# Windowed attention: scores of two steps computed in one block of TensorE, in whole PSUM banks

### Which function is being tuned?

```python
DILATED_PATTERNS = ((128, 1), (512, 4), (2048, 16))
# per pattern: positions regrouped by residue mod d, then a banded window
s = jnp.einsum('bqhd,bkhd->bhqk', q_block, k_two_blocks) * (hd ** -0.5)   # 128 x 256
s = jnp.where(valid, s, -jnp.inf)
m = jnp.max(s, axis=-1); p = jnp.exp(s - m); den = jnp.sum(p, axis=-1)
o = jnp.einsum('bhqk,bkhd->bqhd', p, v_two_blocks)                        # 128 x 64
```

### What was edited?

In an even step, TensorE now does the scores of four units, those of this step and of the next; the odd step has no scores. The four units stand in the same four banks as before, two units side by side in each bank. `pe_score` and `dve_max` get other columns and other thresholds of their waits. The order on VectorE and ScalarE is unchanged.

```diff
-            for u in self.two(j):
-                self.pe_score(w, u)
+            if j % 2 == 0 and j < self.duos:
+                for u in (2 * j, 2 * j + 2, 2 * j + 1, 2 * j + 3):
+                    self.pe_score(w, u)
+
+    def score_place(self, u):
+        return self.s_banks[u % 2], u % 4 // 2 * 2 * P
...
     def pe_score(self, w, u):
-        lo, banks = self.lo(u), self.s_banks[u % 2]
+        lo, (banks, col) = self.lo(u), self.score_place(u)
-        w.wait_ge(self.maxed, u - 1)
+        w.wait_ge(self.maxed, u // 4 * 4 - 1 + u % 2)
...
-            end = w.e.matmul(banks[h][:, lo:2 * P], ...)
+            end = w.e.matmul(banks[h][:, col + lo:col + 2 * P], ...)
...
     def dve_max(self, w, u):
-        w.wait_ge(self.scored, u + 1)
+        w.wait_ge(self.scored, u // 4 * 4 + 2 * (u % 2) + 2)
```

More of the change, by code:

```diff
@@ L973, in pe_score @@
             own = slice(h * HD, (h + 1) * HD)
-            end = w.e.matmul(banks[h][:, lo:2 * P], q[own, at:at + P], k[own, at - P + lo:at + P], start=True, stop=True)
+            end = w.e.matmul(banks[h][:, col + lo:col + 2 * P], q[own, at:at + P], k[own, at - P + lo:at + P], start=True, stop=True)
         end.then_inc(self.scored.h, 1)
@@ L1070, in dve_max @@
     def dve_max(self, w, u):
-        sc, banks, row, lo, j = self.scores[u % 4], self.s_banks[u % 2], self.row(u), self.lo(u), u // 2
-        w.wait_ge(self.scored, u + 1)
+        sc, row, lo, j = self.scores[u % 4], self.row(u), self.lo(u), u // 2
+        banks, col = self.score_place(u)
+        w.wait_ge(self.scored, u // 4 * 4 + 2 * (u % 2) + 2)
         w.wait_ge(self.exped, u - 3)
@@ L1075, in dve_max @@
         for h in range(2):
-            end = w.e.tensor_tensor_reduce(sc[:, h, lo:], banks[h][:, lo:2 * P], self.band[:, lo:],
+            end = w.e.tensor_tensor_reduce(sc[:, h, lo:], banks[h][:, col + lo:col + 2 * P], self.band[:, lo:],
                                            1.0, 3e38, ALU.add, ALU.min, row[:, P + h:P + h + 1])
```

### What does the profiler show before the change?

How to read it: one execution, slowest core, us unless ns; L and a number is a source line. 1 busy time by engine, 2 the same in 40 slices (tenths; PEclk the granted TensorE clock), 3 DMA queues, 4 the chain that set the end, 5 groups by cost and what they waited for, 6 DMA issues and landing times.

```text
span 3488.1 us, 55863 instructions
## 1 busy us (share of the span) xinstructions
PE 3282.3 (94%) x21814; PEld 2766.8 (79%) x21814; DVE 1812.6 (52%) x4048; ACT 1335.1 (38%) x2935; POOL 976.7 (28%) x997
## 2 busy tenths in 40 slices
PE   8999999998999979799998999849999999999997
PEld 6877888776777758589855678739999999999997
DVE  3332233315888878532228944376555555565643
ACT  5112411115888822233226832214343334333331
POOL 4237422653221114233202224302211211122121
PEclk9999999998999989899999999859999999999999
DMA  6325323435444276332221133336666766666663
GB/s 185 94 85 182 118 82 100 142 106 168 133 135 123 79 265 237 119 122 74 73 94 43 50 110 115 116 105 194 212 206 208 213 204 214 205 206 217 204 209 95
DMA packets 430693, 509.33 MB, mean 146 GB/s; under 512 B 32860, under 2 KB 355260, under 8 KB 428510
## 3 DMA queue, kind: packets, MB, share of 16 engines
q1 hardware_dynamic: 416318, 452.79, 40.0%
q0 software_dynamic: 12928, 52.43, 5.7%
q10 hardware_dynamic: 1184, 0.53, 0.1%
HBM read 404.39 MB, written 101.28 MB: 145 GB/s over the span
## 4 chain that ended last, share of the span: by engine, by line
PE 85%; DVE 9%; DMA 2%; issue 2%; POOL 1%; SPq 1%; ACT 1%; POOLq 0%; DVEq 0%; ACTq 0%
PE bank L171 22%; PE bank L173 22%; PE bank L172 22%; PE bank L1002 3%; PE bank L974 3%; PE bank L985 3%; PE bank L1986 2%; DVE w_s L2285 2%; PE bank L1010 1%; DVE w_s L2298 1%; PE bank L2417 1%; PE bank L2714 1%; DVE hit L2838 1%; PE bank L444 1%; DVE w_st L2289 1%
## 5 line engine op out<-in xcount | busy, mean ns | idle before, releaser
L171 PE MATMUL bank<-w_hi,hT_hi 128*128 128x512 f32 x768 | 312.7, 407 | 4.9 <-DVE w_lo L594 4.4
L173 PE MATMUL bank<-w_hi,hT_lo 128*128 128x512 f32 x768 | 304.3, 396 | 0.0
L172 PE MATMUL bank<-w_lo,hT_hi 128*128 128x512 f32 x768 | 304.1, 396 | 0.0
L1035 ACT ACTIVATE probs<-scores,rows 128x256 f32<-128x256 f32 (+1 forms) x576 | 258.8, 451 | 70.5 <-DVE rows L1076 67.7
L2759 ACT ACTIVATE e_sil<-bank 128x256 f32<-128x256 f32 x128 | 49.0, 383 | 493.2 <-PE bank L173 493.2
L1076 DVE CUSTOM_DVE_ANT_0 scores<-bank,band 128x256 f32<-128x256 f32 (+1 forms) x576 | 176.9, 363 | 39.6 <-PE bank L974 39.2
L2806 DVE TENSOR_TENSOR e_hid<-e_sil,bank 128x256 f32<-128x256 f32 x128 | 53.4, 417 | 266.4 <-ACT e_sil L2759 266.4
L2977 POOL DMA_INDIRECT out<-e_y,idx x32 | 51.1, 1596 | 472.7 <-DVE e_y L2942 467.8
L171 PEld LDWEIGHTS bank<-w_hi,hT_hi 128*128 128x128 f32 x768 | 145.4, 189 | 43.6 <-issue 12.9
L173 PEld LDWEIGHTS bank<-w_hi,hT_lo 128*128 128x128 f32 x768 | 145.3, 189 | 34.0
L2955 POOL CAST e_hh<-e_hid 128x256 fp32r<-128x256 f32 x128 | 53.5, 418 | 422.3 <-DVE e_hid L2806 422.2
(11 more groups left out here) (360 smaller groups left out, 10305.7 us busy)
## 6 DMA issues: line engine op xcount, KB each, us to landing
e_raw<-in_w_gate SPq DMA_DIRECT2D x64, 1024.0 KB, 5.3
e_raw<-in_w_up SPq DMA_DIRECT2D x64, 1024.0 KB, 5.9
e_raw<-in_w_down SPq DMA_DIRECT2D x64, 1024.0 KB, 5.3
w_raw<-in_w_in SPq DMA_DIRECT2D x48, 512.0 KB, 4.1
w_ada<-in_w_ada SPq DMA_DIRECT2D x48, 512.0 KB
s_o<-rows SPq DMA_DIRECT2D x288, 66.0 KB, 1.9
o_in<-s_o SPq DMA_DIRECT2D x48, 396.0 KB, 4.5
s_qkT<-qkT SPq DMA_DIRECT2D x48, 256.0 KB, 2.3
```

The lines of the kernel that those rows point to most:

```text
L171: pe.matmul(out, left.hi, right.hi, start=start, stop=False)
L172: pe.matmul(out, left.hi, right.lo, start=False, stop=False)
L173: return pe.matmul(out, left.lo, right.hi, start=False, stop=stop)
L1035: end = w.e.activation(pr[:, h, lo:], sc[:, h, lo:], ACT.Exp, bias=row[:, P + h:P + h + 1], scale=-1.0, accum_out=row[:, P + 2 + h:P + 3 + h])
```

### How fast was the old version?

| | before |
|---|---|
| time, median of runs | 3493.62 us |
| the profiled execution's own time | 3489.97 us |
| its span | 3488.1 us |
| TensorE busy over the span | 94% |
| first attention, from its first to its last score and copy | about 803 to 1232 us |
| in those 429 us: TensorE, VectorE, ScalarE busy | 413.33, 351.15, 353.37 us |
| granted TensorE clock there, share of full speed | 0.99 |

### Faster or slower?

The edit cost 0.58% of the run time.

The changed kernel takes 3513.95 us (median of 6 runs, 3506.14 to 3521.47) against 3493.6 us (6 runs, 3490.89 to 3494.61): 20.35 us more, a ratio of 1.0058 with a 95% interval of 1.0048 to 1.0068.

The account below looks back on a forecast made before the run. TensorE was taken to bound the stage, with slack on VectorE and ScalarE. Odd block gone, matmuls moved and wait added gave +0.38 us (full) or +0.41 (half-width) per pair, times 72: +27 to +30 us, so 3521 us, range 3499 to 3536.

Parts of the forecast that it names:

- The saved entry: Score blocks on TensorE: gathering saves one block start, 0.23 to 0.25 us, in two steps, 72 times: 16 to 18 us.
- The wait: After an odd step's products with v, TensorE stands still 0.6 to 0.65 us for VectorE's copy of outputs.
- The sum for a pair: Two full steps: -1.06 + 0.82 + 0.62 = +0.38 us; two half-width: -0.66 + 0.41 + 0.66 = +0.41 us.
- the moved matmuls: Odd step's score matmuls, done in the even step's block: +0.82 us in full steps, +0.41 in half-width ones.
- the copy of outputs ends last already: Half-width steps: VectorE's copy already ends last, at 0.66 us, so dropping scores makes the odd step no shorter.
- which nothing waits for: VectorE and ScalarE keep their order and finish scores earlier, with nothing waiting for that; no size given.
- The way to the other side: Copy early enough, or other engines pace the steps: only saved entries remain, about 3478 us; chance of faster 0.08.

### Why was the prediction right, and where its sizes were off?

**The outcome.** The change gathers the scores of two steps in one TensorE block, so that after every odd step nothing stands between the products with v and the turn back of their outputs. The prediction held that this wait would outweigh what the gathering saves, and forecast 3521 us; measured were 3513.95. The main cause of the loss is TensorE's wait there for VectorE's copy of those outputs out of PSUM: 0.59 us in the chain, a copy of 0.43 with 0.02 before it and 0.14 behind. With that wait alone put into the kernel before (scores ahead of the products in odd steps, nothing gathered) it took 3528.21 us against 3492.63, 35.6 us more; the changed kernel took 3513.95 against 3493.6.

**The saved entry**, what a block takes beyond its matmuls, was predicted at 0.23 to 0.25 us in two steps, 16 to 18 us in all. Pairs of steps of the changed kernel are 0.20 us shorter than with the wait alone (0.25 in half-width steps, those of 128 x 128 scores). The medians, 3528.21 and 3513.95 us, are 14.3 apart, and the stages 450.97 - 433.90 = 17.1, of which 2.3 lie in the first pair, where the stage starts up. So the kind was right and the size a little high: 14 to 15 us. The products use the array as 128 x 64, the scores as 64 x 128 and the turns as 128 x 128, and the weight loads of products and scores, each of another shape than the block before, start after a gap of 0.17 us:

```profile
890.91 0.68 PEld L1009 LDWEIGHTS bank<-probsT,at_v 128*64 128x64 f32 x12 [0.17 <-issue]
```

The Trainium skill, "TensorEngine Tiling (Array Packing)", section Key Properties, says that changing the tiling mode drains the TensorE. The gap fits that, and gives a size; that the gap is this drain was not tested.

**The wait** was predicted at 0.6 to 0.65 us for an odd step. It was 0.59 in the chain, and a full-width pair with it alone was 0.65 us longer. This was right too.

**The sum for a pair** was predicted at +0.38 us full and +0.41 half width. Measured: +0.45 and +0.28. In full steps 0.07 was missing, 0.05 of it in the moved matmuls, estimated at 0.82 us where the block grew by 1.93 - 1.06 = 0.87. For half-width steps the prediction read that the copy of outputs ends last already, so that the odd step would get no shorter. The chain of the kernel before does not show that: it stays on TensorE, whose scores end at 1013.71 us, with the copy over at 1013.53. It was near a tie, and the price changes little by it. What made the sum too high there is that TensorE was not the only bound before: an even step took 2.13 to 2.24 us where an odd one took 2.05 to 2.11, so a part of the added matmuls probably fell into time that was idle already; no run isolates this. Over 72 pairs both errors nearly cancel, which is luck: 28 us, where 27 to 30 had been forecast.

**The step that failed**, within a forecast that held, is the clause that VectorE and ScalarE finish scores earlier, "which nothing waits for". GpSimd waits for scores: it may rearrange q and k for the next pair of heads once the last scores that read the old ones are done. With scores gathered, that last block comes up to a step sooner, and steps take longer. VectorE does eight subtractions in this stage that form the low part of w_out. Counted back from the start of one of them, GpSimd's pair of copies (some 8 us long) began 6.0 us earlier before the change (997.24 and 1003.26) and 9.1 us earlier after it (1004.99 and 1014.09), so the two no longer overlapped. Five of the eight had taken 2.86 to 3.04 us in the overlap, and all take 1.22 in the changed kernel. Gathering is not needed for it: with nothing gathered and only the scores of odd steps ahead of the products, the copies began 8.2 us earlier, and all eight took 1.22 too. With the subtractions moved four steps later in both kernels, the kernel before went from 3493.26 to 3485.98 us, the changed one took 3512.63, and the distance was 26.65 us. So a cost of 27 to 28 us by the mechanism forecast, less some 6 to 8 us of an unrelated overlap that the new timing took away, gives the 20 measured. The forecast of 3521 us missed those.

**The way to the other side** (other engines pace the steps, so that the wait costs nothing) did not come about, but it is near. When the turns of the probabilities were put before the turn back of outputs in the changed kernel, to cover the copy, it took 3506.17 us, where the 45.9 us of waits removed would give some 3468: TensorE then waited for ScalarE's copy of the turned probabilities in every second pair of plain steps (6.56 and 6.97 us in turn) and in the half-width pairs. The same reordering cost the kernel before 4.7 us (3497.29 against 3492.63). So the wait for the copy of outputs is what costs time now, yet covering it in this way returns only about 8 us; what another way would return is not shown.

### What carries over to other kernels?

Before a block of work is moved, look at what it covers where it stands: a block of 1.06 us that "costs" an entry of 0.2 us may be what hides a 0.6 us trip to another engine and back. Ask also of every engine what it waits for in the moved work, the idle ones too, since an earlier signal moves their work against everybody else's. When covering one wait is to bring the time back, read first which engine's work ends next after it: here it was ScalarE's, and its wait took most of the gain.

### What did the runs show of the hardware that was not expected?

A subtraction on VectorE with two inputs in SBUF (128 x 1024, 1.22 us alone) that starts while GpSimd copies 128 x 2048 from SBUF to SBUF ends 1.08 to 1.09 us after that copy does: 2.86 us in two cases, 3.02 to 3.04 in three. The kernel before with the turns of the probabilities put first has five more cases, with the same 1.08 to 1.09 and 2.75 to 3.08 us. In the ten, 1.67 to 2.00 us of the copy were left at the start. The Trainium skill, "SBUF — State Buffer", section Who interferes with whom, says that such a VectorE instruction contends with a GpSimd instruction that reads SBUF. The Trainium skill, "SBUF — State Buffer", section SBUF: two separate sides, says that whoever starts first has the shared pair of ports for the whole instruction. The trace agrees for this order of start, GpSimd first. VectorE's work on scores, with one input in PSUM and one in SBUF, took 0.28 to 0.29 us beside a GpSimd copy (from 1002.41 us in the kernel before) and as much without one (from 1011.90 us).
